# Weights laid out in DRAM so that each partition's share of a load is one run of bytes

## What was changed

The host stores `w_in`, `w_out`, the experts' weights, the router's weight and `x` turned (`x_t`) in the order in which the partitions take them. The run of bytes of one partition in one load was 1 KB times 8 for `w_in`, 2 KB times 4 for `w_out`, 2 KB times 8 for gate and up, 4 KB times 4 for down, 2 KB times 2 for `x_t` and 64 bytes times 8 for the router; it is now one run of 8, 8, 16, 16, 4 KB and 512 bytes. The bytes, the destinations, the order of the loads and their semaphores are as before.

```diff
--- before.py
+++ after.py
@@ -281,28 +281,19 @@
             def load_piece(l, q):
 
                 n = PIECES * l + q
-                if q < NPIECE:
-                    src = a["w_in"][l, :, q * PIECE:(q + 1) * PIECE].rearrange("(k p) n -> p k n", p=P)
-                else:
-                    h, k = (q - NPIECE) // 2, (q - NPIECE) % 2
-                    src = a["w_out"][l, 512 * k:512 * k + 512, 512 * h:512 * h + 512].rearrange("(k p) n -> p k n", p=P)
-                dst = wraw[n % 2].rearrange("p (k n) -> p k n", n=src.shape[2])
-                sp.dma_start(dst, src).then_inc(wraw_in[n % 2], 16)
+                src = a["w_in"][l, q] if q < NPIECE else a["w_out"][l, q - NPIECE]
+                sp.dma_start(wraw[n % 2], src).then_inc(wraw_in[n % 2], 16)
 
             def load_expert(l, e, r, piece):
                 w = a[("exp_w_gate", "exp_w_up", "exp_w_down")[piece]]
-                k = KF if piece == 2 else KD
-                sp.dma_start(slot[r][piece][:, :].rearrange("p (k n) -> p k n", k=k), w[bass.ds(l * E + e, 1), :, :]
-                             .rearrange("o (k p) n -> p (o k) n", p=P)).then_inc(wexp_in[r][piece], 16)
+                sp.dma_start(slot[r][piece][:, :], w[bass.ds(l * E + e, 1), :, :]
+                             .rearrange("o p n -> p (o n)")).then_inc(wexp_in[r][piece], 16)
 
             for l in range(DEPTH):
                 if l == 0:
                     load_piece(l, 0)
-                    sp.dma_start(xraw[:, 0:2, :], a["x_t"][0:256, :].rearrange("(k p) t -> p k t", p=P))\
-                      .then_inc(xT_in[0], 16)
-                    for i in range(1, 4):
-                        sp.dma_start(xraw[:, 2 * i:2 * i + 2, :], a["x_t"][256 * i:256 * i + 256, :]
-                                     .rearrange("(k p) t -> p k t", p=P)).then_inc(xT_in[i], 16)
+                    for i in range(4):
+                        sp.dma_start(xraw[:, 2 * i:2 * i + 2, :], a["x_t"][i]).then_inc(xT_in[i], 16)
                     sp.dma_start(col[:, :], a["cols"][l]).then_inc(col_in, 16)
                     load_piece(l, 1)
                     sp.dma_start(cst[:, :], a["const"]).then_inc(const_in, 16)
@@ -320,7 +311,7 @@
                     sp.wait_ge(piece_low, (PIECES - 1) * l + q - 1)
                     load_piece(l, q)
                     if q == 4 and l == 0:
-                        sp.dma_start(wr[:, :, :], a["w_router"].rearrange("(k p) e -> p k e", p=P)).then_inc(wr_in, 16)
+                        sp.dma_start(wr[:, :, :], a["w_router"]).then_inc(wr_in, 16)
                         sp.dma_start(xtok[:, :, :], a["x"].rearrange("(j p) n -> p j n", p=P)).then_inc(xtok_in, 16)
                     if q == 4:
 
@@ -1493,16 +1484,23 @@
         np.broadcast_to(x["attn_sinks"][:, None, :], (DEPTH, P, NQ)),
         np.broadcast_to(x["router_bias"][None, None, :], (DEPTH, P, E))], axis=2)
     const, mixc = constants()
+
+    def rows_by_partition(w):
+        return np.ascontiguousarray(w.reshape(w.shape[0], -1, P, w.shape[2]).transpose(0, 2, 1, 3))
+
+    w_in = w_in.reshape(DEPTH, KD, P, NPIECE, PIECE).transpose(0, 3, 2, 1, 4)
+    w_out = x["w_out"][:, rows, :].reshape(DEPTH, 2, 4, P, 2, 512).transpose(0, 4, 1, 3, 2, 5)
     arrays = {
-        "x": x["x"].reshape(T, D), "x_t": np.ascontiguousarray(x["x"].reshape(T, D).T),
-        "w_in": w_in, "w_out": np.ascontiguousarray(x["w_out"][:, rows, :]), "cols": np.ascontiguousarray(percol),
+        "x": x["x"].reshape(T, D), "x_t": np.ascontiguousarray(x["x"].reshape(T, 4, 2, P).transpose(1, 3, 2, 0)),
+        "w_in": np.ascontiguousarray(w_in).reshape(DEPTH, NPIECE, P, KD * PIECE),
+        "w_out": np.ascontiguousarray(w_out).reshape(DEPTH, 4, P, 4 * 512), "cols": np.ascontiguousarray(percol),
         "rowm": np.concatenate([x["gmlp_ln_g"], x["gmlp_ln_b"]], axis=1),
         "ws_t": np.ascontiguousarray(x["gmlp_w_s"].transpose(0, 1, 3, 2)), "gmlp_b_s": x["gmlp_b_s"],
         "rows_mix": np.stack([x["b_out"], x["ln_mix_g"], x["ln_mix_b"]], axis=1),
         "rows_ffn": np.stack([x["ln_ffn_g"], x["ln_ffn_b"]], axis=1),
-        "w_router": x["w_router"], "const": const, "mixc": mixc,
-        "exp_w_gate": x["exp_w_gate"].reshape(DEPTH * E, D, FE), "exp_w_up": x["exp_w_up"].reshape(DEPTH * E, D, FE),
-        "exp_w_down": x["exp_w_down"].reshape(DEPTH * E, FE, D),
+        "w_router": rows_by_partition(x["w_router"][None])[0], "const": const, "mixc": mixc,
+        **{n: rows_by_partition(x[n].reshape(DEPTH * E, -1, x[n].shape[3])).reshape(DEPTH * E, P, -1)
+           for n in ("exp_w_gate", "exp_w_up", "exp_w_down")},
     }
     nc = bacc.Bacc("TRN2", target_bir_lowering=False, num_devices=1)
     a = {n: nc.dram_tensor(f"in_{n}", v.shape, mybir.dt.from_np(v.dtype), kind="ExternalInput").ap()
```

## The computation

```python
D_MODEL, SEQ, DEPTH, N_EXPERTS, TOP_K, D_EXPERT = 1024, 512, 2, 16, 2, 512
for l in range(DEPTH):
    h = x @ w_in[l] + b_in[l]                 # 1024 x 1792
    # conv module, sliding-window attention, spatial gating on slices of h -> cat (512 x 1024)
    m = cat @ w_out[l] + b_out[l]             # 1024 x 1024
    x = layer_norm(DN_ALPHA * x + m, ...)
    gates = group_limited_router(x, w_router, router_bias)      # two of 16 experts per token
    for e in range(N_EXPERTS):
        he = silu(x @ w_gate[e]) * (x @ w_up[e])                # 1024 x 512 each
        y = y + gates[:, e:e+1] * (he @ w_down[e])              # 512 x 1024
    x = layer_norm(DN_ALPHA * x + y, ...)
```

## The kernel as it stood

| what | value |
|---|---|
| time, median of 3 runs | 1259.28 us (1253.27 to 1262.6) |
| span of the profiled execution | 1254.4 us |
| PE busy | 992.5 us, 79% |
| DVE busy | 836.2 us, 67% |
| ACT busy | 645.2 us, 51% |
| POOL busy | 590.1 us, 47% |
| DMA | 122414 packets, 268.97 MB, mean 214 GB/s |
| chain that ended last, by engine | PE 52%, DVE 27%, ACT 9%, issue 4%, DMA 3%, POOL 3% |

### One profiled run, no edit

The page is one execution under the profiler, slowest core; times in us unless marked ns, Lnnn a source line. Parts: engine busy times, 40 slices in busy tenths (PEclk is TensorE's granted clock), DMA queues, the critical chain, the costliest instruction groups (busy, mean ns, idle before and its releaser), DMA issues.

```text
span 1254.4 us, 14528 instructions
## 1 busy us (share of the span) xinstructions
PE 992.5 (79%) x4564; PEld 777.7 (62%) x4564; DVE 836.2 (67%) x923; ACT 645.2 (51%) x688; POOL 590.1 (47%) x305
## 2 busy tenths in 40 slices
PE   5878697379999999999168786983699999999930
PEld 4756576157777777777156565762577777777730
DVE  3996717457777777775659967174576776767745
ACT  4224513067778777786312245120577777777720
POOL 3723634035655555554558136240255555555534
PEclk9999798679999999999579986896799999999975
DMA  8612054069999999943352220531699999999532
GB/s 259 225 68 75 2 196 162 28 241 331 351 348 344 354 333 348 351 162 121 136 167 67 67 75 1 184 138 64 221 346 359 345 334 338 336 358 338 187 116 101
DMA packets 122414, 268.97 MB, mean 214 GB/s; under 512 B 10512, under 2 KB 26032, under 8 KB 121872
## 3 DMA queue, kind: packets, MB, share of 16 engines
q1 hardware_dynamic: 108208, 236.65, 53.4%
q0 software_dynamic: 12000, 23.55, 5.2%
q10 hardware_dynamic: 2176, 8.39, 1.8%
HBM read 263.38 MB, written 24.64 MB: 230 GB/s over the span
## 4 chain that ended last, share of the span: by engine, by line
PE 52%; DVE 27%; ACT 9%; issue 4%; DMA 3%; POOL 3%; ACTq 2%; SPq 0%; DVEq 0%; POOLq 0%
PE bank L373 34%; PE bank L642 9%; DVE wl L943 6%; ACT wh L833 5%; DVE w_up L974 4%; DVE w_down L974 4%; PE bank L599 3%; PE bank L618 2%; DVE moemem L1189 1%; DMA w_up<-y_rows 1%; ACT moemem L825 1%; ACTq L236 1%; PE bank L493 1%; DVE w_up L980 1%; DMA w_gate<-in_w_in 1%
## 5 line engine op out<-in xcount | busy, mean ns | idle before, releaser
L373 PE MATMUL bank<-wh,xTh 128*128 128x512 f32 x656 | 262.8, 401 | 27.3 <-DVE wl L943 20.9
L373 PE MATMUL bank<-wh,xTl 128*128 128x512 f32 x656 | 258.3, 394 | 0.0
L373 PE MATMUL bank<-wl,xTh 128*128 128x512 f32 x656 | 257.9, 393 | 0.0
L1387 POOL TENSOR_TENSOR wl<-w_down,wh 128x2048 fp32r<-128x2048 f32 x33 | 150.9, 4573 | 198.2 <-ACT wh L833 198.2
L943 DVE TENSOR_TENSOR wl<-w_gate,wh 128x2048 fp32r<-128x2048 f32 x69 | 155.2, 2289 | 101.7 <-ACT wh L699 52.8
L943 DVE TENSOR_TENSOR wl<-w_up,wh 128x2048 fp32r<-128x2048 f32 x66 | 149.8, 2291 | 36.6 <-ACT wh L833 35.5
L373 PEld LDWEIGHTS bank<-wh,xTh 128*128 128x128 f32 x656 | 124.8, 190 | 68.7 <-DVE wl L943 36.6
L833 ACT ACTIVATE wh<-w_down 128x2048 fp32r<-128x2048 f32 x66 | 126.8, 1921 | 39.3 <-PE bank L373 39.3
L1327 POOL TENSOR_TENSOR wl<-w_gate,wh 128x2048 fp32r<-128x2048 f32 x19 | 116.4, 6135 | 58.6 <-ACT wh L699 58.5
L373 PEld LDWEIGHTS bank<-wl,xTh 128*128 128x128 f32 x656 | 124.6, 190 | 27.0
L943 DVE TENSOR_TENSOR xTl<-bank,xTh 128x512 fp32r<-128x512 f32 x135 | 89.0, 688 | 77.0 <-ACT xTh L817 38.3
(11 more groups left out here) (197 smaller groups left out, 1526.8 us busy)
## 6 DMA issues: line engine op xcount, KB each, us to landing
w_up<-in_exp_w_up SPq DMA_DIRECT2D x32, 2048.0 KB, 11.1
w_down<-in_exp_w_down SPq DMA_DIRECT2D x32, 2048.0 KB, 8.7
w_gate<-in_exp_w_gate SPq DMA_DIRECT2D x32, 2048.0 KB, 10.8
w_gate<-in_w_in SPq DMA_DIRECT2D x14, 1024.0 KB, 5.4
w_gate<-in_w_out SPq DMA_DIRECT2D x8, 1024.0 KB, 5.0
w_up<-y_rows ACTq DMA_DIRECT2D x8, 1024.0 KB, 5.2
x_rows<-xtok POOLq DMA_DIRECT2D x8, 512.0 KB, 3.0
w_gate<-in_rows_mix SPq DMA_DIRECT2D x2, 1536.0 KB, 6.2
```

What stands on the lines that cost most here:

```text
L373: mm = pe.matmul(out, xs[i], ws[k], start=(first and n == 0), stop=(last and n == 2))
L1387: pool.tensor_tensor(wl[s][:, :], slot[r][p][:, cols], wh[s][:, :].bitcast(F32), ALU.subtract)\
```

## Measured

Change in run time: +1.1%.

| | before | after |
|---|---|---|
| time, median | 1253.33 us (1252.71 to 1262.6, 7 runs) | 1269.13 us (1259.08 to 1277.59, 7 runs) |
| ratio to before | 1 | 1.0109, 95% interval 1.0081 to 1.0137 |
| span of the profiled execution | 1254.4 us | 1267.3 us (its own time 1269.13 us) |
| DMA packets | 122414 | 35758 |
| both expert stages together | 682.34 us | 696.14 us |

The kernel became 1.1% slower by the ratio with its interval; the quotient of the two medians is 1.0126. The before column's median is 1253.33 us over seven runs where three runs had given 1259.28.

A forecast was written before the change was run, and what follows sets the result against it. The prediction took TensorE matmuls and ScalarE and VectorE weight splits to bound the expert stages, with only the start reachable: 1259.3 minus about 2 gives 1257 us, range 1247 to 1264 eight times in ten.

The forecast's parts named there:

- shorter landings of these loads: Both expert stages: gate, up and down loads aren't waited for, so landing them sooner removes 0 us from the end.
- the second weight piece: Start of the kernel: load on the chain, issued at 4.13, landed at 14.93 us; a fifth less of 10.78 is 2 us.
- the start gains 1 to 2 us: Gain taken for the start, the only place the change was said to reach, as the first piece too must come earlier.
- the gathers and the combining loads keep their layout: Loads on the chain, taken as keeping their layout; only the first gather may gain or lose 1 us.
- strongest way to slower: Experts: long runs spread worse over DMA engines, loads bound experts, some 2 us for each of 30, 1315 us; slower by over 1%: 0.08.
- The base: Time of the kernel before from which the forecast subtracted its gain: 1259.3 us.

## Looking back

### Why the prediction was wrong

The main cause: the experts' weights, 16 KB in one run for each partition, are moved in packets of 16 KB (611 ns) where there were packets of 2 and 4 KB (84 and 159 ns). GpSimd's gathers and scatters of 4 KB rows share the DMA engines with them and now land late: the latest scatter took 16.5 us where it had taken 9.4. GpSimd must see a scatter landed before it sets up the next chunk, and had about 4 us to spare; it now waited 17 times, 48.8 us in total, which put gathers and scatters on the chain and made the two expert stages 13.80 us longer, against 12.9 us in the span. TensorE, which had waited only for the first gather of each stage, waited for eight more, and 9.4 us longer in all. With the experts' layout alone the kernel took 1270.43 us where the one before took 1255.2; with the same order by partition cut into runs of 2, 4 or 8 KB, with gaps between them, it took 1253.2, 1253.43 and 1253.95 us, and no loss was left. Runs of 16 KB with gaps weren't tried, so whether such packets do the harm wherever they lie, or only in runs that join on to each other, is open.

Point by point:

- The prediction said that each link of the chain in the experts is TensorE, ScalarE or VectorE, that no expert load is in it, and that shorter landings of these loads remove 0 us: right as far as it goes. Gate loads landed in 8.5 us instead of 10.8 and up loads in 9.9 instead of 11.1, and nothing was gained there. Also in the changed kernel no expert load is on the chain.
- It said that the second weight piece lands earlier and that the start gains 1 to 2 us by it. The landing was right: 9.35 us instead of 10.78, and the matmuls behind it began at 20.13 us instead of 21.63. (Its working was off: 3 MB lie in front of this piece and 4 MB with it.) The gain didn't reach the end. VectorE's first operation ahead of the convolution's multiply-adds took 1.84 us where it had taken 0.55, so that these began only 0.22 us earlier. Why that operation took longer wasn't tried. At 160.75 us the lead was 0.63 us; the 168 matmuls from there took 41.14 us instead of 38.37, with a granted clock of 0.94 instead of 1.00 from 161 to 206 us; and the first expert stage began at 250.07 us, 1.02 us later than before. With the mixing stage's layout alone the ratio was 0.9987 (0.9975 to 0.9999), about 1.6 us of 1255.2, and its first expert stage also began at 250.07 us. In its profile the gain lies between the two expert stages, 274.76 us instead of 278.86; but with the experts' layout alone, where the mixing loads are as before, this stretch took 274.83 us as well. So no gain from the start is shown.
- It said that the gathers and the combining loads keep their layout, so that at most the first gather may gain or lose 1 us: this is the step that failed. It counted the transfers that the change doesn't touch as unchanged. They kept their packets of 159 ns, but the gathers landed in 10.1 us instead of 8.4 and the scatters in 10.5 instead of 8.5 (medians), and the latest scatter in 16.5 instead of 9.4. The first gather of each stage was indeed harmless (3.37 us for 3.46, and 5.20 for 4.79); the ones that count are the 33 behind them, and the scatters weren't priced at all. Their slack, 12.5 us from issue to copy against 8.5 us of landing, stood in the timeline before and would have shown that 4 us were the whole margin.
- Its strongest way to slower was that the rate of the loads falls by a tenth and that they then bound the experts, 1315 us: the side was right and the mechanism wasn't. From 400 to 540 us, in the first expert stage of both kernels, the rate was 348 GB/s before and 334 after, 4% less, but the DMA engines were busy 97% before and only 89% after, and none of the waits listed for the engines is for an expert load. So the loads had room left. What cost time is how long a small transfer takes to land beside others. (The price of this rival was also high: 6.3 MB at nine tenths of 341 GB/s take 20.5 us, 1 us more than 19.5 and not 2, unless the bytes of gathers and scatters are taken off the rate first.)
- The predicted time was 1257 us with a range up to 1264 us, and 1269.13 us was measured, 12.1 us above it. The base was too high: it was 1259.28 us from three runs, and seven runs give 1253.33. From that base the forecast of 2 us less is missed by about 18 us by the medians, of which the expert stages have 13.80 us.

That the turns between queues are taken packet by packet is argued from the late rows at the end of a scatter and from the growth of the landings with the packet, and most rows, which start beside few packets of loads, don't show it; no run changed only the order in which an engine serves its queues. The Trainium skill, in "DMA: Bandwidth & Descriptors", section "SWDGE vs HWDGE vs iDMA", gives, for the packets that GpSimd builds, 4096 bytes or less as the preferred size, and calls a packet the boundary at which a DMA engine switches context. The long packets of this case are those of SyncE's loads; with them there was no loss at 4 KB (ratio 0.999), a wait of GpSimd for scatters that begins at 8 KB (1.0 us in total) with no loss of time yet (0.9998), and 1.1% at 16 KB.

### What to carry to other kernels

A transfer that isn't changed can still be slowed by one that is: list all queues that move data in the stage, and for each small transfer on a semaphore chain read the slack between its landing and its use. Here one run of 16 KB in each partition brought the gate and up loads in earlier and let the gathers and scatters beside them land later; runs of 2, 4 and 8 KB showed no loss of time, and with 8 KB the slack was just used up. The one load that was waited for, at the start of this kernel, landed 1.43 us earlier, and nothing of that was left when the experts began. So an earlier landing is worth only what arrives at the end.

### What the runs showed of the hardware

A packet took 84 ns for 2 KB, 159 for 4 KB, 309 for 8 KB and 611 for 16 KB at the median. Per byte, 16 KB is 9% cheaper than 2 KB (8 times 84 is 672 ns against 611) and only 4% cheaper than 4 KB (4 times 159 is 636), so more than half of what 16 KB give over 2 KB is had at 4 KB (36 of 61 ns).

The loss at 16 KB isn't even: in the first expert stage long stretches ran at the old pace (41.17 us for two experts from 259.03 us, 41.68 before), and then a row of late scatters followed, three on the chain between 324.83 and 380.55 us, each issued only when the one before had landed. That fits the wider spread of the times: 1259.08 to 1277.59 us over seven runs, where the kernel with runs of 4 KB stayed between 1250.57 and 1257.1 us over ten.
